# One encoder layer (attention, S5, SwiGLU): the S5 state input and both scans move by one weight tile

**Profile.** The page is one execution under the profiler, slowest core; times in us unless marked ns, Lnnn a source line. Parts: engine busy times, 40 slices in busy tenths (PEclk is TensorE's granted clock), DMA queues, the critical chain, the costliest instruction groups (busy, mean ns, idle before and its releaser), DMA issues.

```text
span 1386.0 us, 23702 instructions
## 1 busy us (share of the span) xinstructions
PE 1371.2 (99%) x9106; PEld 1180.5 (85%) x9106; DVE 949.6 (69%) x1300; ACT 688.5 (50%) x978; POOL 132.9 (10%) x190
## 2 busy tenths in 40 slices
PE   9998999999999999999999999999999999999998
PEld 7887888888888888887888888888888888888886
DVE  7989999999986699557655555555555554545454
ACT  5453555554547775335544545445454443333333
POOL 1851111100000000000222220000000000000001
PEclk9999999999999999999999999999999999999999
DMA  8777676656665686664666666666766666666663
GB/s 296 218 245 214 212 213 207 202 182 214 190 174 159 196 291 210 191 191 124 194 188 191 185 193 182 188 190 187 229 183 188 189 188 192 197 194 189 196 196 122
DMA packets 93554, 273.45 MB, mean 197 GB/s; under 512 B 15682, under 2 KB 26306, under 8 KB 93092
## 3 DMA queue, kind: packets, MB, share of 16 engines
q1 hardware_dynamic: 86388, 265.12, 62.9%
q0 software_dynamic: 3264, 3.35, 0.8%
q10 hardware_dynamic: 3824, 3.90, 0.8%
HBM read 267.01 MB, written 5.31 MB: 196 GB/s over the span
## 4 chain that ended last, share of the span: by engine, by line
PE 90%; DVE 4%; POOL 3%; DMA 1%; issue 1%; SPq 0%; ACT 0%; DVEq 0%; ACTq 0%; POOLq 0%
PE bank L1602 41%; PE bank L1604 21%; PE bank L1617 7%; PE bank L1616 7%; PE bank L1618 7%; POOL sq_t L463 1%; DVE wlo L970 1%; PE bank L1712 1%; PE bank L1734 1%; DMA raw<-wstream 1%; PE bank L1692 1%; POOL base L463 0%; DVE scratch L996 0%; PE bank L1633 0%; PE bank L1635 0%
## 5 line engine op out<-in xcount | busy, mean ns | idle before, releaser
L970 DVE TENSOR_TENSOR wlo<-raw,whi 128x1024 fp32r<-128x1024 f32 x463 | 567.4, 1226 | 313.3 <-ACT whi L559 309.7
L559 ACT ACTIVATE whi<-raw 128x1024 fp32r<-128x1024 f32 x463 | 489.4, 1059 | 455.0 <-PE bank L1604 244.1
L1602 PE MATMUL bank<-act,whi 128*128 128x512 f32 x2304 | 584.3, 395 | 8.1 <-DVE act L974 3.7
L1602 PEld LDWEIGHTS bank<-act,whi 128*128 128x128 f32 x2304 | 414.5, 189 | 87.5 <-issue 6.5
L1604 PEld LDWEIGHTS bank<-act,wlo 128*128 128x128 f32 x2304 | 314.5, 190 | 22.7
L1604 PE MATMUL bank<-act,wlo 128*128 128x256 f32 x2304 | 321.2, 282 | 0.0
L1616 PE MATMUL bank<-whi,mid 128*128 128x512 f32 x340 | 132.3, 389 | 0.0
L1617 PE MATMUL bank<-wlo,mid 128*128 128x512 f32 x340 | 132.3, 389 | 0.0
L1618 PE MATMUL bank<-whi,mid 128*128 128x512 f32 x340 | 132.3, 389 | 0.0
L1616 PEld LDWEIGHTS bank<-whi,mid 128*128 128x128 f32 x340 | 63.8, 188 | 13.3
L1617 PEld LDWEIGHTS bank<-wlo,mid 128*128 128x128 f32 x340 | 63.8, 188 | 13.2
(11 more groups left out here) (190 smaller groups left out, 1152.2 us busy)
## 6 DMA issues: line engine op xcount, KB each, us to landing
raw<-wstream SPq DMA_DIRECT2D x463, 512.0 KB, 3.7
bt<-b_rows SPq DMA_DIRECT2D x8, 512.0 KB, 6.0
lrow<-lam_dram POOLq DMA_DIRECT2D x96, 32.0 KB, 4.4
lnrow<-lnrows SPq DMA_DIRECT2D x3, 1024.0 KB, 7.8
xraw<-xT SPq DMA_DIRECT2D x8, 256.0 KB, 6.5
bs<-b_states SPq DMA_DIRECT2D x8, 256.0 KB, 5.4
tb<-lag_dram SPq DMA_DIRECT2D x32, 64.0 KB, 3.3
hp<-xtok SPq DMA_DIRECT2D x4, 512.0 KB, 4.7
```

The source lines that it names most:

```text
L559: act.activation(whi[:, c % SPL, :], raw[:, c % RAW, :], ACT.Copy).then_inc(hi_ready, 1)
L970: dve.tensor_tensor(wlo[:, c % SPL, :], raw[:, c % RAW, :], whi[:, c % SPL, :].bitcast(F32), ALU.subtract).then_inc(lo_ready, 1)
L1602: pe.matmul(bank[:, :], whi[:, s, i * P:(i + 1) * P], both, start=start and i == 0, stop=stop and i == kn - 1)
```

**Timings so far.**

| | before |
|---|---|
| time, median of 3 runs | 1388.42 us (1386.37 to 1389.41) |
| profiled execution, span from the first to the last instruction | 1386.0 us |
| TensorE matmul busy | 1371.2 us (99%) |
| VectorE busy | 949.6 us (69%) |
| ScalarE busy | 688.5 us (50%) |
| TensorE's share of the chain that ended last | 90% |
| mean granted TensorE clock | 0.999 |

**Task.**

```python
proj = x @ w_in[l]
q, k, v, u, g_att, g_ssm = jnp.split(proj, splits, axis=-1)
...
y_att = _neighbourhood_attention(heads(q), heads(k), heads(v), na_rpb[l]) @ w_na_out[l]
ug = u.astype(jnp.float32).reshape(bsz, seq, S5_GROUPS, S5_GROUP)
y_f = _s5_scan(ug, ..., reverse=False)
y_b = _s5_scan(ug, ..., reverse=True)
y_s = jax.nn.gelu((y_f + y_b + s5_d[l] * ug).reshape(bsz, seq, S5_WIDTH))
y_s = y_s * jax.nn.sigmoid(y_s @ w_glu[l] + b_glu[l])
mix = (g_att * y_att + g_ssm * (y_s @ w_s5_out[l])) @ w_out[l]
h = _layer_norm(DEEPNORM_ALPHA * x + mix, ln1_g[l], ln1_b[l])
ff = (jax.nn.silu(h @ w_ffn_gate[l]) * (h @ w_ffn_up[l])) @ w_ffn_down[l]
x = _layer_norm(DEEPNORM_ALPHA * h + ff, ln2_g[l], ln2_b[l])
```

**Modification.** In heads 1 to 7 ScalarE keeps the lags at tile 2, behind the copy of the transposed attention weights, instead of at tile 1. VectorE scans at tiles 2 and 4 instead of 1 and 3, and rotates back at tiles 3 and 5 instead of 2 and 4, in all heads. TensorE computes the next head's state input and lag blocks behind tile 11, ahead of the transposes, instead of behind tile 10. No operation is added or removed.

```diff
                         if j == 0:
                             softmax_norm(f - 1)
-                        if j == 1:
-                            keep_lags(f)
                         if j == 2:
                             pt_copy(f - 1)
+                            keep_lags(f)
...
                     if j == 9 and f + 1 < KS:
                         table(f + 1)
-                    if j in (1, 3):
-                        scan(f, j // 2)
                     if j in (2, 4):
+                        scan(f, j // 2 - 1)
+                    if j in (3, 5):
                         turn_back(f, j // 2 - 1)
...
+                    if f + 1 < KS and j == 11:
+                        s5_in(f + 1)
+                        blocks(f + 1)
                     if j == (11 if f < HEADS - 1 else 9):
                         transposes(f)
-                    if f + 1 < KS and j == 10:
-                        s5_in(f + 1)
-                        blocks(f + 1)
```

**Outcome.** The edit cost 0.71% of the run time.

The changed kernel takes 1396.88 us (median, 1396.28 to 1399.60) against 1387.82 us for the kernel before in the same comparison: ratio 1.0071, 95% interval 1.0059 to 1.0083. It is 9.1 us slower. The profiled spans differ by 8.7 us (1394.7 against 1386.0).

What follows compares the result with a forecast made beforehand. The prediction took TensorE to set the pace in the head loop; 5 + 1 - 1.4 = 4.6 us longer, from a median of 1388.4 to 1393. It predicted 1392.5 us, between 1388 and 1397.

Steps and rivals of the forecast that it cites:

- The added wait for tile 6: TensorE, heads 1 to 6: VectorE's split of tile 6 ends 1.92 us later; wait about 0.8 us each, 5 us in all.
- The gain of a single interruption: TensorE, end of head: one interruption of the weight tiles instead of two saves 0.2 us for each of seven heads, 1.4 us.
- Head 0: Head 0, already waiting 1.90 us for tile 6: first scan waits behind the split of tile 2, adding about 1 us.
- ScalarE's later lag copy and the later lag store: Head loop: both were said to fall into slack, with no cost.
- The way to the other side: VectorE, tiles 3 to 6: split of tile 6 keeps its margin, no new wait, 1387 us; chance of faster 0.06.

Runs made afterwards that it cites:

- only the head's end changed: Against the kernel before, only state input, lag blocks and lag copy moved later; scans and back-rotations at their old tiles: 1388.23 us, ratio 1.0012.

**Why the prediction was right in direction and too small.**

**The main cause.** VectorE's split of a tile (the subtraction that makes its low part) must be done before TensorE can take that weight tile, and each direction of the S5 scan ends with a back-rotation on VectorE (`turn_back`). The change put both back-rotations behind the split of tile 3, which cannot start before tile 0 has been used. In the kernel before the first of them was done ahead of it. This first back-rotation adds 1.93 us between the splits of tiles 3 and 6. VectorE is then busy 13.94 of 14.18 us there, and the 1.23 us by which the split of tile 6 used to be early (it ended at 370.92, TensorE took the tile at 372.15) do not cover the added work. In each of heads 1 to 6 TensorE takes tile 6 1.04 us late. With the scans and back-rotations put back alone the kernel took 1388.2 us, against 1386.8 for the kernel before; the changed one had taken 1396.9 against 1387.8. With only the first back-rotation ahead of the split of tile 3 and the second direction at its old place it took 1387.9, and with 1.1 us less work in the second back-rotation 1388.8. All three removed the waits of heads 1 to 6.

**The added wait for tile 6, foretold as 0.8 us in each of heads 1 to 6, 5 us in all: the wait came where it was foretold, but for another back-rotation, and the term was too small.** It measured 1.04 us, and the heads lost 1.22 us each, 7.3 in all. The forecast held that the second back-rotation delays the split of tile 6, because it moves from ahead of the split of tile 5 to behind it. That move cannot do so: the second back-rotation stands ahead of the split of tile 6 in both kernels. What newly stands there is the first one, which the forecast did not mention. Both take about the same time (1.92 and 1.93 us), so the delay of 1.92 us came out nearly right by luck. By the forecast's own times the wait was 372.84 less 372.15, so 0.69 us, which it wrote as about 0.8. Two gaps were missing. Forming the next head's table used to have other work between it and the second back-rotation; now it follows directly and waits for its result. The last operation of the back-rotation starts at 377.12 and the next one at 377.92, 0.80 us later, where before the next one came 0.61 us later (366.15 to 366.76). And TensorE starts 0.14 us after the split's end. 0.69 + 0.19 + 0.14 = 1.02. After the wait TensorE is also slower to be back at its pace: from tile 6 to tile 7 it takes 2.85 to 2.88 us in place of 2.79. Head 5 lost 0.34 us more between tiles 7 and 8, for which the cause stays open.

**The gain of a single interruption, foretold as 0.2 us for each of seven heads, 1.4 us: it did not come.** From the start of tile 10 to the next tile 0 the kernel before takes 9.38 us in most heads. With only the head's end changed it takes 9.33, so one interruption fewer is worth 0.05 us. The tile ahead of an interruption takes 2.89 us to the next operation in place of 2.79, and this is now paid once. But the transposes take 0.63 us up to tile 0 in place of 0.57, and the 0.20 us of idle time that stood ahead of the weight loads after the blocks now stands ahead of the transposes, where it is as long. In the whole change even the 0.05 are lost: VectorE is late enough that the split of tile 11, which used to have the state input to hide behind, is only just done in time. At the end of head 2, for instance, that split ends at 228.85 and TensorE takes the tile at 228.92; it is 2.96 us from the start of tile 11 to that of the next operation (228.92 to 231.88), in place of 2.88.

**Head 0, foretold as 1 us.** It lost 1.52 us up to its tile 6 and 1.46 up to the next head. Of this 0.63 us is no work of the change: VectorE's split ahead of the first scan started at 102.41 in place of 101.78, and up to there nothing had been altered. The work of the change is 0.89 us: 0.69 of idle time ahead of the split of tile 2, where the first scan now waits, and 0.19 in the gap behind the second back-rotation. So the foretold 1 us was about right.

**ScalarE's later lag copy and the later lag store, foretold to fall into slack: right.** With these late and the scans at their old tiles the waits for tile 6 were gone, and heads 1 to 6 took 41.03 us each against 41.01.

**The way to the other side, that the chain from tile 3 to tile 6 starts early enough to keep its margin, did not happen.** The split of tile 3 starts 4.24 us after tile 0 in both kernels (359.01 after 354.77, 366.58 after 362.34). VectorE had time to spare, but ahead of that split, where the forecast's own reason, the release of tile 0, keeps the splits from using it.

The sum, term by term: the wait of 5 us became 7.3 in the heads (6.3 of it at tile 6 itself), the 1 us of head 0 became 1.46, and the gain of 1.4 did not come: 8.75 us in the trace where 4.6 were foretold. So of the 4.15 us that were missed, 2.3 lie in the heads, 1.4 in the gain and 0.5 in head 0.

**What to carry to other kernels.**

An engine with a low share of the span can still set the pace in one stretch: look for the gate that opens the stretch (here the release of a buffer), list the work between it and the deadline, and compare that with the time between the two. Moving an operation from ahead of such a gate to behind it costs its whole length less the margin that the deadline had, plus the gaps that arise where it now stands next to an operation that needs its result. When two moves are made together, price them together: here the scans moved alone cost twice as much as the whole change (18.6 us against 9.1), and by the traces it is because the other half put 3 us of TensorE work where the late split could hide.

**What the runs showed of the hardware that was not expected.**

A VectorE operation that waited for the one just before it started later than one that did not. Behind the last operation of a back-rotation, of 0.69 us, the table's product, which waits for its result, started 0.80 us after it, and a copy that does not wait 0.61 us after it. These are two different followers. Within a back-rotation the second product started 0.60 us after the first, and the sum, which waits for it, 0.71 to 0.72 us after the second. The Trainium skill, "VectorE: DVE Perf Modes", section "The DRAIN you can't avoid", says of a row of eight copies that a semaphore after each costs nothing extra. It does not say whether each copy there waited for the one before; for operations that wait, the 0.11 to 0.19 us here decide.

TensorE started 0.14 us after the end of the split that it waited for, in the changed kernel (380.62 to 380.76) as with the scans alone late (387.66 to 387.80).

TensorE's granted clock after head 0's wait for tile 6 was not the same in all executions. In the window from 123 to 127 us it was 0.57 in the kernel before, so for most of it the lower of its two levels (1.2 and 2.4 GHz), and 1.00 in the kernel with only the head's end changed. The waits ahead of it were nearly equal: 0.77, 0.30 and 1.90 us in the first, 0.76, 0.27 and 1.89 in the second. Of each the line of the same stretch (busy time by engine, then the granted clock, the share of the DMA engines and GB/s):

```profile
123.00:127.00 4.00, 3.72 (x10) 2.97 (x11) 4.00 (x7) 0.00 (x0) 1.14 (x3) 0.57 0.95 253
```

```profile
123.00:127.00 4.00, 3.84 (x21) 3.38 (x22) 4.00 (x7) 0.00 (x0) 1.01 (x3) 1.00 0.92 248
```

The group of products behind the wait took 3.60 us in the first and 2.06 in the second. What decides between them stays open. In the four other traces it fell in three and stayed at 1.00 in the one with the shortened rotation. These 1.5 us alone shift the start of head 1 in a single trace, so a difference in head 0 between two traces is to be read with care.
